# Fifteen of 31 depthwise-convolution taps to ScalarE and GpSimd, and the SSM carry to GpSimd

**Profile.** How to read it: one execution, slowest core, us unless ns; L and a number is a source line. 1 busy time by engine, 2 the same in 40 slices (tenths; PEclk the granted TensorE clock), 3 DMA queues, 4 the chain that set the end, 5 groups by cost and what they waited for, 6 DMA issues and landing times.

```text
span 10760.2 us, 156030 instructions; the slowest of 8 cores (10604.2 to 10760.2 us)
## 1 busy us (share of the span) xinstructions
PE 6136.1 (57%) x44928; PEld 4624.4 (43%) x44928; DVE 6157.0 (57%) x12057; ACT 2754.4 (26%) x6892; POOL 4871.4 (45%) x3636
## 2 busy tenths in 40 slices
PE   3411355764467455764466555866567745785558
PEld 1310234653356334653354433644445533563336
DVE  2043676377734776278744677257743777337771
ACT  1010222332133222332133222323223321332223
POOL 1234165247622165247624566245642476226662
PEclk7655677876678777877677777867677766676667
DMA  9987223642246323642244322643235422463225
GB/s 151 165 102 96 81 92 110 213 160 84 81 165 206 106 94 104 215 160 94 81 161 163 135 91 90 206 144 127 98 127 174 162 79 81 153 200 106 88 85 188
DMA packets 492925, 1404.01 MB, mean 130 GB/s; under 512 B 38720, under 2 KB 196672, under 8 KB 491584
## 3 DMA queue, kind: packets, MB, share of 16 engines
q1 hardware_dynamic: 323136, 1277.63, 35.8%
q0 software_dynamic: 168960, 116.40, 8.7%
HBM read 1459.94 MB, written 96.47 MB: 145 GB/s over the span
## 4 chain that ended last, share of the span: by engine, by line
PE 41%; POOL 18%; DVE 14%; DMA 11%; issue 11%; ACT 4%; DVEq 0%; ACTq 0%; POOLq 0%; another core or an unknown queue 0%; SPq 0%
PE PSB L529 26%; PE PSB L557 9%; POOL X L565 6%; POOL ACC L708 6%; POOL BF L708 4%; DVE ACC L708 4%; DMA wg_s<-w_gate 3%; POOL ACTB L548 3%; PE PSB L512 2%; DMA wd_s<-w_down 2%; DMA wu_s<-w_up 2%; DMA WS<-wu_s 1%; DMA X<-xT 1%; DVE TMP L516 1%; DVE HNF L522 1%
## 5 line engine op out<-in xcount | busy, mean ns | idle before, releaser
L529 PE MATMUL PSB<-HNB,WS 128*128 128x256 bf16 x24576 | 3359.4, 303 | 1166.4 <-ACT TMP L546 577.9
L529 PEld LDWEIGHTS PSB<-HNB,WS 128*128 128x128 bf16 x24576 | 2624.2, 108 | 1852.7 <-issue 1330.3
L548 POOL TENSOR_TENSOR ACTB<-TMP 128x256 bf16<-128x256 f32 x1408 | 1318.9, 937 | 3661.2 <-ACT TMP L546 2079.0
L557 PE MATMUL PSB<-ACTB,WS 128*128 128x256 bf16 x11264 | 1467.9, 298 | 669.4 <-ACT TMP L563 537.4
L653 DVE SCALAR_TENSOR_TENSOR ACC<-HNF,PR,ACC 128x256 f32<-128x256 f32 x3840 | 1624.5, 502 | 0.0
L565 POOL TENSOR_TENSOR X<-X,TMP 128x256 f32<-128x256 f32 x512 | 1237.4, 2427 | 796.1 <-ACT TMP L563 693.1
L557 PEld LDWEIGHTS PSB<-ACTB,WS 128*128 128x128 bf16 x11264 | 1190.2, 106 | 913.8 <-issue 688.0
L516 DVE RECIPROCAL TMP<-TMP 128x256 f32<-128x256 f32 x144 | 251.9, 1749 | 2269.9 <-ACT TMP L514 2269.9
L546 ACT ACTIVATE TMP<-PSB 128x256 f32<-128x256 f32 x1408 | 539.9, 383 | 2188.3 <-POOL ACTB L548 1400.4
L708 POOL TENSOR_TENSOR ACC<-CT,ACC 128x512 f32<-128x512 f32 x512 | 814.2, 1590 | 395.3 <-DVE ACC L774 395.3
L708 POOL TENSOR_TENSOR BF<-ACC 128x512 bf16<-128x512 f32 x512 | 690.2, 1348 | 90.7 <-POOL ACC L708 36.0
(11 more groups left out here) (130 smaller groups left out, 6696.3 us busy)
## 6 DMA issues: line engine op xcount, KB each, us to landing
WS<-wg_s SPq DMA_DIRECT2D x704, 512.0 KB, 4.9
WS<-wu_s SPq DMA_DIRECT2D x704, 512.0 KB, 4.3
WS<-wd_s SPq DMA_DIRECT2D x512, 704.0 KB, 5.7
WS<-cin_s SPq DMA_DIRECT2D x128, 512.0 KB, 4.6
WS<-cout_s SPq DMA_DIRECT2D x64, 512.0 KB, 4.2
WS<-swa_s SPq DMA_DIRECT2D x64, 512.0 KB, 3.4
WS<-swb_s SPq DMA_DIRECT2D x64, 512.0 KB, 3.3
wg_s<-w_gate POOLq DMA_DIRECT2D x44, 512.0 KB, 35.4
```

The source lines that it names most:

```text
L529: S.op('pe', lambda e, kc=kc: e.matmul(pst, wv[:, kc, h * 128:(h + 1) * 128], rhs3[:, kc, :], start=(kc == 0), stop=(kc == nk - 1)), reads ...
L548: S.op('pool', lambda e, pb=pb, j=j: e.tensor_tensor(out=q.ACTB3[:, j, :], in0=q.TMP3[:, pb, :], in1=q.TMP3[:, 2, :], op=ALU.mult), reads= ...
L557: S.op('pe', lambda e, wd=wd, h=h, kc=kc, khalf=khalf, pbase=pbase: e.matmul(q.PO[pbase + h], wd[:, kc, h * 128:(h + 1) * 128], q.ACTB3[:, ...
```

**Old kernel.**

- time, median of 2 runs: 10733.81 us (10670.01 to 10797.62)
- the profiled execution: time / span of its slowest core: 10761.78 us / 10760.2 us
- spans of the 8 cores: 10604.2 to 10760.2 us
- PE busy: 6136.1 us (57%)
- DVE busy: 6157.0 us (57%)
- Pool busy: 4871.4 us (45%)
- ACT busy: 2754.4 us (26%)
- DMA, mean: 130 GB/s

**Task.**

```python
D_MODEL, BATCH, SEQ, DEPTH, CONV_WIDTH = 1024, 16, 2048, 4, 31
SSM_GROUPS, SSM_STATE, D_FF = 64, 64, 2816

def conv_mixer(h, w_in, b_in, dw, dw_b, ln_g, ln_b, w_out):
    a, gate = jnp.split(h @ w_in + b_in, 2, axis=-1)
    u = a * jax.nn.sigmoid(gate)
    u = lax.conv_general_dilated(u, dw[:, None, :], window_strides=(1,), padding=[(CONV_WIDTH - 1, 0)],
                                 dimension_numbers=('NWC', 'WIO', 'NWC'),
                                 feature_group_count=D_MODEL) + dw_b
    ...                                   # LayerNorm, silu
    return un @ w_out

def ssm_mixer(h, lam_re, lam_im, log_dt, b_re, b_im, c_re, c_im, d, w_a, w_b):
    ...
    bu = jnp.einsum('blgh,gph->blgp', ug, b_bar)
    _, states = lax.associative_scan(_ssm_combine, (a, bu), axis=1)   # x_t = lam_bar * x_(t-1) + bu_t
    y = jnp.einsum('blgp,ghp->blgh', states, c_c).real.reshape(bsz, L, D_MODEL)
    ...

def reference(...):
    h = x
    for i in range(DEPTH):
        ...                               # mix by i % 3: pool, conv, ssm
        h = h + mix
        h = h + swiglu(rmsnorm(h, ffn_norm[i]), w_gate[i], w_up[i], w_down[i])
    return rmsnorm(h, final_norm)
```

**Change tried.** In the convolution, DVE keeps taps 0 to 15. ScalarE multiplies the input by the weight of each of taps 16 to 30 (`activation` with a per-partition scale), into a second accumulator in the free part of ACC for tap 16 and into two alternating temporaries for the others; Pool adds these to the second accumulator. Eight DVE adds join the two accumulators. The loop yields 3.0 after each of 16 steps, where it yielded 1.3 twice for each of 31 taps. In the SSM mixer, the six 128x4 operations that rotate the carry leave DVE, and the two ScalarE copies of the last column go; Pool computes the rotation right after the scans, into WLR and WLI with a key for each chunk, and DVE adds it in the chunk's next block. The two yields of an iteration go from 3.3 and 3.2 to 4.5 each.

```diff
--- before.py
+++ after.py
@@ -620,7 +620,8 @@
             p = q.p
             ACC3 = ACC[:, 0:8 * NT].rearrange("p (c n) -> p c n", n=NT)
             kAC = keys('ACCc', 8)
-            S.rekey('ACC', kAC)
+            kAC2 = keys('ACCd', 8)
+            S.rekey('ACC', kAC + kAC2 + ['ACCt0', 'ACCt1'])
             CH3 = v3(q.CONVH, HP)
             kch = p + 'CONVH'
             if first:
@@ -644,7 +645,13 @@
                 yield 3.6
             S.op('act', lambda e: e.activation(out=CH3, in_=HNF3[:, :, NT:NT + HP], func=AF.Copy), reads=keys('HNF', 8), writes=[kch])
             o0 = HP - (CONV_W - 1)
-            for k in range(CONV_W):
+            KD = 16
+            ACC2 = ACC[:, 2048:4096].rearrange("p (c n) -> p c n", n=NT)
+            TT = [ACC[:, 4096:4096 + NT], ACC[:, 4096 + NT:4096 + 2 * NT]]
+            kTT = ['ACCt0', 'ACCt1']
+            ti_ = 0
+            for kk in range(KD):
+                k = kk
                 for c in range(8):
                     if k == 0:
                         S.op('dve', lambda e, c=c: e.tensor_scalar(out=ACC3[:, c, :], in0=HNF3[:, c, o0:o0 + NT], scalar1=pc('conv_dw', c), scalar2=pc('conv_dw_b', c),
@@ -653,9 +660,23 @@
                         S.op('dve', lambda e, c=c, k=k: e.scalar_tensor_tensor(out=ACC3[:, c, :], in0=HNF3[:, c, o0 + k:o0 + k + NT], scalar=pc('conv_dw', k * 8 + c),
                                                                                in1=ACC3[:, c, :], op0=ALU.mult, op1=ALU.add),
                              reads=['HNF%d' % c, 'PR', kAC[c]], writes=[kAC[c]])
-                    if c == 3:
-                        yield 1.3
-                yield 1.3
+                k2 = KD + kk
+                if k2 < CONV_W:
+                    for c in range(8):
+                        if k2 == KD:
+                            S.op('act', lambda e, c=c, k2=k2: e.activation(out=ACC2[:, c, :], in_=HNF3[:, c, o0 + k2:o0 + k2 + NT], func=AF.Identity,
+                                                                           scale=pc('conv_dw', k2 * 8 + c)), reads=['HNF%d' % c, 'PR'], writes=[kAC2[c]])
+                        else:
+                            tb_ = ti_ % 2
+                            ti_ += 1
+                            S.op('act', lambda e, c=c, k2=k2, tb_=tb_: e.activation(out=TT[tb_], in_=HNF3[:, c, o0 + k2:o0 + k2 + NT], func=AF.Identity,
+                                                                                    scale=pc('conv_dw', k2 * 8 + c)), reads=['HNF%d' % c, 'PR'], writes=[kTT[tb_]])
+                            S.op('pool', lambda e, c=c, tb_=tb_: e.tensor_tensor(out=ACC2[:, c, :], in0=ACC2[:, c, :], in1=TT[tb_], op=ALU.add),
+                                 reads=[kAC2[c], kTT[tb_]], writes=[kAC2[c]])
+                yield 3.0
+            for c in range(8):
+                S.op('dve', lambda e, c=c: e.tensor_tensor(out=ACC3[:, c, :], in0=ACC3[:, c, :], in1=ACC2[:, c, :], op=ALU.add),
+                     reads=[kAC[c], kAC2[c]], writes=[kAC[c]])
             for c in range(8):
                 S.op('act', lambda e, c=c: e.activation(out=q.BF3[:, c, :], in_=ACC3[:, c, :], func=AF.Copy), reads=[kAC[c]], writes=[p + 'BF%d' % c])
             for c in range(8):
@@ -700,8 +721,8 @@
             S.rekey('ACC', kAC)
             A = lambda i: ACC[:, i * 512:(i + 1) * 512]
             if first:
-                S.op('dve', lambda e: e.memset(q.WLR[:], 0.0), writes=[p + 'WLR'])
-                S.op('dve', lambda e: e.memset(q.WLI[:], 0.0), writes=[p + 'WLI'])
+                S.op('dve', lambda e: e.memset(q.WLR[:], 0.0), writes=[p + 'WLR%d' % c for c in range(8)])
+                S.op('dve', lambda e: e.memset(q.WLI[:], 0.0), writes=[p + 'WLI%d' % c for c in range(8)])
             yield from rmsnorm(q, 'mix_norm', L, 'f32')
             for c in range(8):
                 S.op('act', lambda e, c=c: e.activation(out=q.HNB3[:, c, :], in_=HNF3[:, c, HP:HP + NT], func=AF.Copy), reads=['HNF%d' % c], writes=[p + 'HNB%d' % c])
@@ -752,23 +773,13 @@
                     tt('dve', A(0), [kAC[0]], A(0), [kAC[0]], A(1), [kAC[1]], ALU.add)
                     tt('dve', A(1), [kAC[1]], St, ['ST'], q.PGF[:], q.kPGF, ALU.mult)
                     tt('dve', A(2), [kAC[2]], A(2), [kAC[2]], A(1), [kAC[1]], ALU.subtract)
-                    yield 3.3
-                    wlr = q.WLR[:, 4 * c:4 * c + 4]
-                    wli = q.WLI[:, 4 * c:4 * c + 4]
-                    rc = SM[:, 12 * 32 + 4 * c:12 * 32 + 4 * c + 4]
-                    rs = SM[:, 13 * 32 + 4 * c:13 * 32 + 4 * c + 4]
-                    sm = lambda i: q.SMQ[:, 4 * i:4 * i + 4]
-                    ksm = lambda i: [p + 'SMi%d' % i]
+                    yield 4.5
+                    injr = q.WLR[:, 4 * c:4 * c + 4]
+                    inji = q.WLI[:, 4 * c:4 * c + 4]
                     v0r = A(0).rearrange("p (a b) -> p a b", b=SB)[:, :, 0]
                     v0i = A(2).rearrange("p (a b) -> p a b", b=SB)[:, :, 0]
-                    tt('dve', sm(0), ksm(0), rc, ['SM'], wlr, [p + 'WLR'], ALU.mult)
-                    tt('dve', sm(1), ksm(1), rs, ['SM'], wli, [p + 'WLI'], ALU.mult)
-                    tt('dve', sm(2), ksm(2), rs, ['SM'], wlr, [p + 'WLR'], ALU.mult)
-                    tt('dve', sm(3), ksm(3), rc, ['SM'], wli, [p + 'WLI'], ALU.mult)
-                    tt('dve', sm(4), ksm(4), sm(0), ksm(0), sm(1), ksm(1), ALU.subtract)
-                    tt('dve', sm(5), ksm(5), sm(2), ksm(2), sm(3), ksm(3), ALU.add)
-                    tt('dve', v0r, [kAC[0]], v0r, [kAC[0]], sm(4), ksm(4), ALU.add)
-                    tt('dve', v0i, [kAC[2]], v0i, [kAC[2]], sm(5), ksm(5), ALU.add)
+                    tt('dve', v0r, [kAC[0]], v0r, [kAC[0]], injr, [p + 'WLR%d' % c], ALU.add)
+                    tt('dve', v0i, [kAC[2]], v0i, [kAC[2]], inji, [p + 'WLI%d' % c], ALU.add)
                     wr_, wi_ = A(3 + par), A(5 + par)
                     kwr, kwi = kAC[3 + par], kAC[5 + par]
                     S.op('dve', lambda e, Rt=Rt, wr_=wr_: e.tensor_tensor_scan(out=wr_, data0=Rt, data1=A(0), initial=0.0, op0=ALU.mult, op1=ALU.add),
@@ -777,8 +788,16 @@
                          reads=['RT', kAC[2]], writes=[kwi])
                     wlast_r = wr_.rearrange("p (a b) -> p a b", b=SB)[:, :, SB - 1]
                     wlast_i = wi_.rearrange("p (a b) -> p a b", b=SB)[:, :, SB - 1]
-                    S.op('act', lambda e, wlr=wlr, wlast_r=wlast_r: e.activation(out=wlr, in_=wlast_r, func=AF.Copy), reads=[kwr], writes=[p + 'WLR'])
-                    S.op('act', lambda e, wli=wli, wlast_i=wlast_i: e.activation(out=wli, in_=wlast_i, func=AF.Copy), reads=[kwi], writes=[p + 'WLI'])
+                    rc = SM[:, 12 * 32 + 4 * c:12 * 32 + 4 * c + 4]
+                    rs = SM[:, 13 * 32 + 4 * c:13 * 32 + 4 * c + 4]
+                    sm = lambda i: q.SMQ[:, 4 * i:4 * i + 4]
+                    ksm = lambda i: [p + 'SMi%d' % i]
+                    tt('pool', sm(0), ksm(0), rc, ['SM'], wlast_r, [kwr], ALU.mult)
+                    tt('pool', sm(1), ksm(1), rs, ['SM'], wlast_i, [kwi], ALU.mult)
+                    tt('pool', sm(2), ksm(2), rs, ['SM'], wlast_r, [kwr], ALU.mult)
+                    tt('pool', sm(3), ksm(3), rc, ['SM'], wlast_i, [kwi], ALU.mult)
+                    tt('pool', injr, [p + 'WLR%d' % c], sm(0), ksm(0), sm(1), ksm(1), ALU.subtract)
+                    tt('pool', inji, [p + 'WLI%d' % c], sm(2), ksm(2), sm(3), ksm(3), ALU.add)
                     xre = q.BF[:, par * 1024:par * 1024 + 512]
                     xim = q.BF[:, par * 1024 + 512:par * 1024 + 1024]
                     kxr = [p + 'BF%d' % (par * 4), p + 'BF%d' % (par * 4 + 1)]
@@ -794,7 +813,7 @@
                         if pending[6]:
                             epilogue(pending[0])
                     pending = (c, b, xre, xim, kxr[0], kxi[0], b == NT // SB - 1)
-                    yield 3.2
+                    yield 4.5
             emit_cmm(*pending[:6])
             epilogue(pending[0])
             yield 3.0
```

**Outcome.** The edit cost 7.4% of the run time.

The kernel after takes 11628.68 us in the median of 13 runs (11382.08 to 11674.45), against 10830.59 us in the median of ten runs of the kernel before. The ratio is 1.0737, with a 95% interval of 1.0597 to 1.0877: slower by about 7%.

The account below looks back on a forecast made before the run. The prediction took DVE to bound the convolution and nearly bound SSM iterations, with Pool's adds partly in series and Pool inside the SSM recurrence: 10734 + 320 (convolution) + 100 (SSM) = about 11150 us, range 10650 to 11650.

Parts of the forecast that it names:

- the two prices: Convolution stage: 146 us if DVE locks Pool out (56 + 90), about 105 us if they overlap, against 102.8 us of taps before.
- I take +20 us a pass, +320 us: Convolution: the loss taken for the split of taps between DVE and Pool, over 16 passes.
- the locked case: Convolution: DVE locks Pool out, so the parts add, 56 + 90 = 146 us, 43 us more than before.
- The overlapped case: Convolution: DVE and Pool overlap, the stage takes about 105 us, no gain.
- +6 to +9 us a pass: SSM: lone iterations about 10 us, about 7 beside the FFN about 19 us; net 223 against 214 us, about +100 us.
- The other side: Pool not locked out: convolution stage about 90 us, SSM iterations save 1 to 2 us, 460 us, giving 10270 us; faster 0.17.

**Why the forecast had the right sign and half the size.**

The forecast was 11150 us, +416 us on 10734 us; the measured ratio of 1.0737 makes it +790 us on the same base. The main cause of the outcome is the convolution: DVE's dense run of taps keeps Pool from executing until it ends, so 51 us of taps and 98 us of Pool's adds and FFN products stand in series, 156 us a pass where 31 taps on DVE alone took 105 us. With the convolution part alone the kernel was 572 us slower. When DVE's taps were made to wait for Pool, the held Pool operation vanished and the whole changed kernel became 464 us faster.

- **What bounds the stage, and the two prices.** I said that DVE's taps bound it, that DVE would need about 56 us and Pool 90 us, and that if locked out they would add to 146 us. Measured: 51 us of taps, 98 us of gap (82 us of adds at 0.73 us, and FFN products between them) and 7 us of joins. The mechanism was right, and its price within 10 us. Two readings behind it were off without much effect: the convolution of before is 248 DVE operations and not 256, and an undisturbed 128x512 Pool operation takes 1.27 us and not 1.585, so that the adds took 82 us and not 90.
- **The step that failed: "I take +20 us a pass, +320 us".** This averaged the locked case (+43 us) with an overlapped one (no gain, no loss), as if both were about as likely. The traces spoke for the locked one: in the kernel before, 14 of 16 passes on the slowest core, and 107 of 128 on all cores, already show a Pool operation held for 62 to 96 us until the taps end. In the kernel after it is 127 of 128. The way from the first tap to the work behind the taps grew by 40 us a pass (114 to 154.6), near the 43 us of the locked case: 16 x 40 = 640 us, against 572 us measured with that part alone. The term of 320 us was too small by about 250 us.
- **The overlapped case was priced too low too.** I gave it 105 us. In the six passes (of 256, with and without the SSM part) in which it occurred by itself the stage took 125 us, and 126 to 128 us where DVE was made to wait for Pool, since taps went from 0.40 to 0.78 us and adds from 0.73 to 0.86. So even without lock-out the split does not beat 105 us.
- **SSM: right sign, half the size, partly the wrong reason.** I expected +6 to +9 us a pass, taken as +100 us (16 times that is 96 to 144): lone iterations down to 10 us, and those beside the FFN longer because the larger yields press the FFN together. Measured: +12 us a pass (193.1 to 205.1), +195 us with that part alone. The yields alone left a pass at 193.4 us, and the carry on Pool with the old yields gave 204.0 us. About 9 of the 12 us are beside the FFN, where DVE's waits for PE's input products (L768, L747 before) grew from 10.3 to 26.0 us a pass, and from 10.3 to 23.5 with the old yields too. By what way Pool's longer queue delays them was not separated. Nor did lone iterations get cheaper: they took 12.0 us instead of 11.4. There Pool's six small operations take 1.4 us in an iteration (rows below), Pool is idle for only 1.7 us of it (2.8 before), and DVE, which before waited for nothing there but ScalarE, now waits 3.4 us in every second iteration for a PE result that waits for Pool's last product.
- **The other side.** A convolution stage of 90 us needed Pool not to be locked out and not to slow the taps. Neither held.

The small operations in lone iterations of the kernel after, 5400 to 5485 us, seven iterations (busy us, mean ns):

```profile
L729 POOL TENSOR_TENSOR SMQ<-SM,ACC 128x4 f32<-128x4 f32 x28 | 7.1, 284 | 6.9 <-DVE ACC L785 6.5
...
L745 DVE SCALAR_TENSOR_TENSOR TMP<-HNF,PR,PSB 128x256 f32<-128x256 f32 x4 | 1.9, 481 | 13.5 <-PE PSB L740 13.5
...
L729 POOL TENSOR_TENSOR WLI<-SMQ 128x4 f32<-128x4 f32 x7 | 1.4, 202 | 0.0
L729 POOL TENSOR_TENSOR WLR<-SMQ 128x4 f32<-128x4 f32 x7 | 1.4, 202 | 0.0
```

They give Pool's new load: (7.1 + 1.4 + 1.4) / 7 = 1.4 us an iteration. DVE was relieved of 1.9 us an iteration (in six lone iterations of the kernel before the six operations took 8.2, 1.8 and 1.7 us by group, 11.7 us in all), and gives it back as waiting: 13.5 us before L745 in seven iterations, 1.9 us each.

What decides whether a Pool operation is held stays open, but the traces of the eight kernels narrow it. Beside the first eight taps, which read one tensor from SBUF, Pool operations went through even after 11.9 us of idleness, unless they started in the last 0.7 us before the first tap with two. Beside the taps with two SBUF inputs, and where DVE was not made to wait, no operation went through after more than 2.92 us of idleness, and none was held after less than 2.5 us, except two that started within about 1 us of the first such tap and those of the first pass, which followed a DMA issue. Between 2.5 and 2.9 us both happened. No run set this idle time on purpose.

The lock-out seems to cost the kernel before as well: in its 21 passes in which nothing was held the taps took 109 us instead of 105, but the way was 106.4 us instead of 114.0 in the median. A version of that kernel with DVE made to wait was not tried. Nor were the new yields of the convolution changed alone; ScalarE worked off 16 FFN products and 8 output copies within the way of every steady pass, before and after, so they did not change how much FFN work stands in it.

**What to carry to other kernels.**

Before work is moved from VectorE to GpSimd, look in the trace for GpSimd operations that started during VectorE's dense runs: if a short one is held until the run ends, as in most passes here, expect the two to work in series, and price the move as the sum of both. If they must run side by side, a dependency that makes VectorE pause every few operations can be worth more than it costs (464 us here); and a stage that holds back another stream has to be judged by when the next engine in order gets through, not by the length of the stage.

**What the runs showed of the hardware.**

- A GpSimd operation of 0.73 us was held for 44 us (16 taps), 69.5 us (24 taps) and 62 to 96 us (31 taps) by back-to-back VectorE operations of 0.40 us each with two SBUF inputs, not just for one of them. It ended 0.6 us after the last of them.
- Once interleaved, both engines keep going and slow each other: taps 0.78 us instead of 0.40, adds 0.86 us instead of 0.73. With the same instructions in the same order, 6 of 256 passes of the convolution split in two fell into this state and 250 into the other.
- On GpSimd a 128x4 product cost 0.20 to 0.28 us, against 0.73 us for 128x256.
